# Routing of the last token tile: order of its steps, a top-8 instruction, and other fillers

## The diff under test

For the last tile: the statistics and the scaled rows are taken in halves (VectorE scales one half of the rows), the transposes go to banks 4 and 6, `modulate` signals after each chunk and `router` takes the chunks in the order in which both engines finish them. VectorE runs `choose_experts` of tile 3 before the last `modulate`, and TensorE runs `ranks` of tile 3 before the last router. `choose_experts` finds both maxima in all tiles with one top-8 instruction. The table's void entry is built with one operation in place of two. Fillers: 512, 128 in front of the last transposes become 512; 512, 128 behind them go; 256 stays ahead of tile 3's ranks; and 512, 512, 512 in front of the last ranks become one of 256.

```diff
                 def router(t):
-                    pe.wait_ge(h_act, e + 1)
-                    pe.wait_ge(h_dve, e + 1)
-                    for k in range(KC):
+                    chunks = range(KC)
+                    if t == NT - 1:
+                        chunks = (0, 4, 1, 5, 2, 6, 3, 7)
+                    else:
+                        pe.wait_ge(h_act, 4 * e + 4)
+                        pe.wait_ge(h_dve, 4 * e + 4)
+                    for n, k in enumerate(chunks):
+                        if t == NT - 1:
+                            pe.wait_ge((h_act, h_dve)[k // 4], 4 * e + k % 4 + 1)
...
-                pe.wait_ge(ro_lg, nth(l, ro_lg, NT - 1))
-                keep_warm(5, 512, 128)
-                columns_of_x(l, 1, NT - 1, (4, 1))
-                keep_warm(5, 512, 128)
-                router(NT - 1)
-                pe.wait_ge(hs_ev, nth(l, hs_ev, 2 * (NT - 1)))
-                rows_of_h(NT - 1)
+                keep_warm(5, 512)
+                columns_of_x(l, 1, NT - 1, (4, 6))
                 keep_warm(5, 256)
                 ranks(NT - 2)
+                router(NT - 1)
+                rows_of_h(NT - 1)
                 entries(NT - 2)
-                keep_warm(5, 512, 512, 512)
+                keep_warm(5, 256)
                 ranks(NT - 1)
                 keep_warm(5, 256)
                 entries(NT - 1)
-                pe.wait_ge(x_mid, nth(l, x_mid, 20))
+                pe.wait_ge(hs_ev, nth(l, hs_ev, 2 * NT))
                 mm(ps[:, 4, 96:96 + NE], ones, before[:, NT, :], start=True, stop=True).then_inc(ro_wm, 1)
...
+            def statistics_by_halves(l):
+
+                t, h0, h1 = NT - 1, slice(0, HALF), slice(HALF, D)
+                act.wait_ge(x_mid, nth(l, x_mid, 4 * t + 2))
+                A(xn[t % 2][:, h0], X[:, t, h0], ACT.Square, accum_out=first_half[:, 0:1]).then_inc(st_sq, 1)
+                act.wait_ge(st_sq, nth(l, st_sq, 10))
+                A(first_half[:, 1:2], first_half[:, 0:1], ACT.Identity, bias=epsc[:, :], scale=1.0 / D).then_inc(st_sq, 1)
+                act.wait_ge(x_mid, nth(l, x_mid, 4 * t + 4))
+                A(xn[t % 2][:, h1], X[:, t, h1], ACT.Square, accum_out=stat[:, 0, 1, t:t + 1]).then_inc(st_sq, 1)
+                act.wait_ge(st_sq, nth(l, st_sq, 12))
+                A(stat[:, 1, 1, t:t + 1], stat[:, 0, 1, t:t + 1], ACT.Sqrt, bias=first_half[:, 1:2], scale=1.0 / D).then_inc(st_rt, 1)
...
                 def choose_experts(t):
-                    for q in range(2):
-                        best = top[:, q, t:t + 1]
-                        step(V.tensor_reduce(best, lfm[:, :], AX.X, ALU.max))
-                        step(V.scalar_tensor_tensor(out=lt[:, :], in0=lfm[:, :], scalar=best, in1=falling,
-                                                    op0=ALU.is_ge, op1=ALU.mult))
-                        step(V.tensor_reduce(tidx[:, q, t:t + 1], lt[:, :], AX.X, ALU.max))
+                    step(V.max(best[:, t, :], lfm[:, :]))
+                    for q in (1, 0):
+                        last = V.scalar_tensor_tensor(out=lt[:, q, :], in0=lfm[:, :], scalar=best[:, t, q:q + 1], in1=falling,
+                                                      op0=ALU.is_ge, op1=ALU.mult)
+                    step(last)
+                    for q in range(TOPK):
+                        if q:
+                            step(V.scalar_tensor_tensor(out=lt[:, 1, :], in0=oh[:, 0, t, :], scalar=-128.0, in1=lt[:, 1, :],
+                                                        op0=ALU.mult, op1=ALU.add))
+                        step(V.tensor_reduce(tidx[:, q, t:t + 1], lt[:, q, :], AX.X, ALU.max))
                         step(V.tensor_scalar(oh[:, q, t, :], falling, tidx[:, q, t:t + 1], None, ALU.is_equal))
-                        if q == 0:
-                            step(V.scalar_tensor_tensor(out=lfm[:, :], in0=oh[:, 0, t, :], scalar=-3e30, in1=lfm[:, :],
-                                                        op0=ALU.mult, op1=ALU.add))
...
                 choose_group(NT - 2)
                 root(l, 1, NT - 1).then_inc(st_dg, 1)
-                modulate(l, 1, NT - 1, 1)
+                dve.wait_ge(st_dg, norm_event(l, 1, NT - 1) + 1)
+                V.tensor_scalar(xn[0][:, HALF:D], X[:, NT - 1, HALF:D], stat[:, 2, 1, NT - 1:NT], None, ALU.mult) \
+                    .then_inc(xn_ok, 1)
                 choose_experts(NT - 2)
+                modulate(l, 1, NT - 1, 6)
                 place(NT - 2)
...
-                step(V.tensor_scalar(tabz[:, :, :], found, 0.0, 8192.0, ALU.is_equal, ALU.mult))
-                V.scalar_tensor_tensor(out=tabs[:, :, 0:NE], in0=found, scalar=half_less_1, in1=tabz[:, :, :],
-                                       op0=ALU.add, op1=ALU.add).then_inc(ro_tok, 1)
+                V.tensor_scalar(tabs[:, :, 0:NE], found, -1.0, void_half, ALU.mult, ALU.add).then_inc(ro_tok, 1)
```

More of the change, by code:

```diff
@@ L42 @@
 MAGIC = 12582912.0
+VOID = 8192
 ROWS = TAPS + 3 + 9 + 3 + 2
@@ L92, in constants @@
     token = np.arange(NT)[None, None] * P + i[:, None, None] + 0 * np.arange(TOPK)[None, :, None]
-    entry = np.stack([2 * token + 1, 2 * (TOPK * token + np.arange(TOPK)[None, :, None]) + 1], axis=1)
+    entry = VOID - np.stack([2 * token, 2 * (TOPK * token + np.arange(TOPK)[None, :, None])], axis=1)
     row = np.tile(np.arange(P)[None] % BR, (P, 1))
@@ L96, in constants @@
     group = np.tile(64 - np.arange(NE)[None] // EPG, (P, 1))
-    c["iota"] = f(np.concatenate([row, entry.reshape(P, 2 * TOPK * NT), falling, group, (i // BR)[:, None] - 1], axis=1))
+    c["iota"] = f(np.concatenate([row, entry.reshape(P, 2 * TOPK * NT), falling, group, VOID + (i // BR)[:, None]], axis=1))
     return c
@@ L142, in trunk @@
         group_of = at(iota_, P + 2 * TOPK * NT + NE, NE)
-        half_less_1 = iota_[:, P + 2 * TOPK * NT + 2 * NE:P + 2 * TOPK * NT + 2 * NE + 1]
+        void_half = iota_[:, P + 2 * TOPK * NT + 2 * NE:P + 2 * TOPK * NT + 2 * NE + 1]
         epsc = sb("epsc", [P, 1])
@@ L151, in trunk @@
         stat = sb("stat", [P, 3, 2, NT])
+        first_half = sb("first_half", [P, 2])
         prm_ = sb("prm", [P, CH])
@@ L276, in trunk @@
         lfm = kept(NE)
-        lt = kept(NE)
-        top = kept(2, NT)
+        lt = kept(2, NE)
+        best = kept(NT, 8)
         tidx = kept(2, NT)
@@ L290, in trunk @@
         eden = rt(NT)
-        tabz = rt(2, NE)
         ohw = rt(2 * NT, NE)
@@ L481, in trunk @@
             (fpar_in, 128), (par_in, 224),
-            (st_sq, 10), (st_rt, 10), (st_dg, 10), (n_mm, 20), (h_act, 10), (h_dve, 10),
+            (st_sq, 12), (st_rt, 10), (st_dg, 10), (n_mm, 20), (h_act, 10), (h_dve, 10),
             (cv_mm, 5), (cv_sig, 3), (cv_glu, 2), (cv_tap, 2 * TAPS),
@@ L564, in trunk, with row_banks @@
         GRP = ((0, LS), (LS, T))
+        def row_banks(t):
+            return (2, 3) if t < NT - 1 else (4, 6)
         def tap(m, j):
@@ L874, in _ @@
             pool.wait_ge(mods_ok, 3)
-            pool.wait_ge(h_act, NT)
-            pool.wait_ge(h_dve, NT)
+            pool.wait_ge(h_act, 4 * NT)
+            pool.wait_ge(h_dve, 4 * NT)
             for k in range(KC):
@@ L1070, in columns_of_x @@
                 e = norm_event(l, n, t)
-                pe.wait_ge(xn_ok, e + 1)
+                pe.wait_ge(xn_ok, 11 * l + 5 * n + t + 1 + (n and t == NT - 1))
                 rows = ycomb[t][:, 1, :] if l and n == 0 else xn[t % 2]
@@ L1094, in _ @@
             for t in range(2, NT):
-                pe.wait_ge(h_act, t - 1)
-                pe.wait_ge(h_dve, t - 1)
+                pe.wait_ge(h_act, 4 * (t - 1))
+                pe.wait_ge(h_dve, 4 * (t - 1))
                 columns_of_x(0, 0, t, ((0, 1), (2, 3))[t % 2])
@@ L1118, in tile_modulated @@
                 def tile_modulated(t):
-                    pe.wait_ge(h_act, norm_event(l, 0, t + 1))
-                    pe.wait_ge(h_dve, norm_event(l, 0, t + 1))
+                    pe.wait_ge(h_act, 4 * norm_event(l, 0, t + 1))
+                    pe.wait_ge(h_dve, 4 * norm_event(l, 0, t + 1))
                 if l:
@@ L1384, in router @@
                     e = norm_event(l, 1, t)
-                    pe.wait_ge(h_act, e + 1)
-                    pe.wait_ge(h_dve, e + 1)
-                    for k in range(KC):
+                    chunks = range(KC)
[7 more added lines that the diff above has]
+                            pe.wait_ge((h_act, h_dve)[k // 4], 4 * e + k % 4 + 1)
                         last = mm(ps[:, 1, 36 * t:36 * t + 36], hT[:, k, t * P:(t + 1) * P], wr[:, k, :],
-                                  start=(k == 0), stop=(k == KC - 1))
+                                  start=(n == 0), stop=(n == KC - 1))
                     last.then_inc(ro_mm, 1)
@@ L1410, in rows_of_h @@
                         for i in range(4):
-                            last = tr(ps[:, 2 + q, i * P:(i + 1) * P], hT[:, 4 * q + i, t * P:(t + 1) * P], ident)
```

(41 more changed lines are left out.)

## The computation

```python
h = rmsnorm(x, n2) * (1 + sc2) + sh2
# hier_moe
lc = (t @ rc_w + rc_b).astype(jnp.float32)              # 4 groups
grp = lax.top_k(lc, 1)[1][:, 0]
lf = (t @ rf_w + rf_b).astype(jnp.float32).reshape(N, N_GROUPS, EXPERTS_PER_GROUP)
top_l, top_i = lax.top_k(lf[rows, grp], TOP_K)          # 2 of the 8 in the group
gw = jax.nn.softmax(top_l, axis=-1) * pg[:, None]
eid = grp[:, None] * EXPERTS_PER_GROUP + top_i
order = jnp.argsort(flat_e)                             # tokens sorted by expert, in padded blocks
...
def run(args):
    tok, e = args
    xb = t[tok]
    return (jax.nn.silu(xb @ e_gate[e]) * (xb @ e_up[e])) @ e_down[e]
```

## Where the time went without the edit

| | |
|---|---|
| time, median of 3 (range) | 1454.91 us (1453.15 to 1457.25) |
| profiled execution: its time, its span | 1463.86 us, 1462.0 us |
| TensorE products busy | 1268.9 us (87%) |
| VectorE busy | 696.1 us (48%) |
| ScalarE busy | 330.7 us (23%) |
| mean DMA rate over the span | 245 GB/s |
| chain that ended last | TensorE 63%, DMA 15%, VectorE 13%, issue 3%, ScalarE 3% |

### Profiler output for the unedited kernel

The page is one execution under the profiler, slowest core; times in us unless marked ns, Lnnn a source line. Parts: engine busy times, 40 slices in busy tenths (PEclk is TensorE's granted clock), DMA queues, the critical chain, the costliest instruction groups (busy, mean ns, idle before and its releaser), DMA issues.

```text
span 1462.0 us, 17916 instructions
## 1 busy us (share of the span) xinstructions
PE 1268.9 (87%) x6924; PEld 747.4 (51%) x6924; DVE 696.1 (48%) x1544; ACT 330.7 (23%) x663; POOL 259.1 (18%) x265
## 2 busy tenths in 40 slices
PE   3899998988998989999887999898899988899770
PEld 1456465446555434656443976544555554455440
DVE  3326466556344355464333377553654534344335
ACT  4411114410333112111112411443013411111112
POOL 4210110000101224333321008100000022333220
PEclk9899999999999879999999999999999999999996
DMA  9747430143407889999998551202650489999985
GB/s 349 272 178 266 173 112 1 58 151 151 163 29 270 335 327 389 409 413 390 373 411 338 212 196 27 90 30 81 222 230 29 166 339 419 418 417 418 418 321 221
DMA packets 74679, 358.57 MB, mean 245 GB/s; under 512 B 13325, under 2 KB 22411, under 8 KB 39400
## 3 DMA queue, kind: packets, MB, share of 16 engines
q1 hardware_dynamic: 59164, 324.39, 57.0%
q0 software_dynamic: 12704, 22.03, 4.2%
q10 hardware_dynamic: 2732, 11.08, 1.9%
HBM read 340.36 MB, written 31.23 MB: 254 GB/s over the span
## 4 chain that ended last, share of the span: by engine, by line
PE 63%; DMA 15%; DVE 13%; issue 3%; ACT 3%; POOL 1%; SPq 1%; ACTq 0%; POOLq 0%; DVEq 0%
PE ps L1321 9%; PE ps L1478 8%; PE ps L1493 7%; DMA work<-h_scratch,tabs 6%; PE ps L1243 5%; DMA hT<-in_exp_up 3%; PE ps L1204 3%; PE ps L1113 3%; PE ps L985 2%; PE ps L1150 2%; PE ps L1175 2%; PE ps L1038 2%; PE ps L1347 2%; DMA ring<-in_exp_up 2%; PE ps L1076 2%
## 5 line engine op out<-in xcount | busy, mean ns | idle before, releaser
L1478 PE MATMUL ps<-ring,work 128*64 128x256 f32 x1312 | 154.5, 390 | 7.9 <-DMA ring<-in_exp_up 7.9
L1321 PE MATMUL ps<-ring,yT 128*128 128x512 f32 x320 | 141.6, 596 | 0.0
L1478 PEld LDWEIGHTS ps<-ring,work 128*64 128x64 f32 x1312 | 98.8, 142 | 79.7 <-issue 36.3
L912 POOL DMA_INDIRECT y_scratch<-work,tabs x56 | 66.5, 1187 | 307.1 <-DVE work L2406 307.1
L907 POOL DMA_INDIRECT work<-h_scratch,tabs x60 | 62.2, 1037 | 281.0 <-DVE tabs L2300 255.4
L2086 DVE SCALAR_TENSOR_TENSOR work<-work,prmT 128x655 f32<-128x655 f32 x120 | 97.8, 894 | 0.0
L1321 PEld LDWEIGHTS ps<-ring,yT 128*128 128x128 f32 x320 | 59.3, 190 | 68.7 <-issue 68.6
L1243 PE MATMUL ps<-hT,ring 128*128 128x512 f32 x192 | 88.6, 604 | 1.1 <-DVE ring L2103 1.1
L1851 ACT ACTIVATE work<-ps 64x256 f32<-64x256 f32 x56 | 21.0, 375 | 291.1 <-PE ps L1478 291.0
L1478 PE MATMUL ps<-inv_s,work 128*64 128x256 f32 x304 | 71.4, 389 | 4.2 <-DMA mix_s<-in_exp_up 2.7
L1478 PE MATMUL ps<-mix_s,work 128*64 128x256 f32 x304 | 71.4, 390 | 0.0
(11 more groups left out here) (411 smaller groups left out, 2202.1 us busy)
## 6 DMA issues: line engine op xcount, KB each, us to landing
ring<-in_exp_gate SPq DMA_DIRECT2D x41, 1024.0 KB, 10.0
ring<-in_exp_up SPq DMA_DIRECT2D x41, 1024.0 KB, 13.6
ring<-in_ada_w SPq DMA_DIRECT2D x39, 1024.0 KB, 6.8
tables<-in_exp_down SPq DMA_DIRECT2D x25, 1024.0 KB, 12.8
ring<-in_exp_down SPq DMA_DIRECT2D x22, 1024.0 KB, 11.3
inv_s<-in_exp_gate SPq DMA_DIRECT2D x19, 1024.0 KB, 9.2
mix_s<-in_exp_up SPq DMA_DIRECT2D x19, 1024.0 KB, 12.5
ring<-in_w_in SPq DMA_DIRECT2D x16, 1024.0 KB, 8.8
```

What stands on the lines that cost most here:

```text
L912: pool.indirect_dma_start(Y_half, bass.IndirectOffsetOnAxis(ap=rows.bitcast(U32), axis=0), ye[:, s, :], None, bounds_check=2 * T * TOPK - ...
L1321: done = mm(ps[:, bank, :], yT[:, k, t * P:(t + 1) * P], wo[k // 2][:, k % 2, h * HALF:(h + 1) * HALF], start=(first and k == chunks[0]), ...
L1478: last = mm(ps[BR * q:BR * q + BR, 1, 0:FE], xe[:, s, kb, BR * h:BR * h + BR], w[q][:, k, :], start=(k == 0), stop=(k == KC - 1))
```

## Forecast, written ahead of the run

A serial chain at the end of each layer's routing was taken as the bound: 4.2 us gained per layer, 8.4 in both, less 3 for TensorE's clock, leaving 5.4: 1449.5 us, range 1443.5 to 1455.

## Measured

Change in run time: -0.32%.

| | before | changed |
|---|---|---|
| time, median of 20 runs each (range) | 1454.75 us (1449.50 to 1461.14) | 1450.84 us (1443.94 to 1457.35) |
| ratio, 95% interval | | 0.9968 (0.9957 to 0.9980) |
| profiled execution: its time, its span | 1463.86, 1462.0 us | 1446.13, 1444.1 us |
| TensorE products busy | 1268.9 us | 1247.3 us |
| VectorE busy | 696.1 us | 694.3 us |

A forecast was written before the change was run, and what follows sets the result against it.

The forecast's parts named there:

- The end of the routing is a serial chain: End of each layer's routing: nothing runs beside a serial chain to the first gather; an earlier table shifts nearly everything behind it.
- the weight transfers stop while the chain runs: End of routing: weight transfers stop, the next ones waiting for the first gather; 94 and 61 GB/s behind the table.
- What carries it is the new order: Layer 0, last tile: choice and ranks of tile 3 moved ahead, so placing starts at about 450.4, 3.7 us earlier.
- The last router was not in time: Layer 0: the last router takes chunks as they come and ends at about 450.7 us, in time for the placing.
- Halving the statistics and the scaled rows buys nothing more: Last tile: halved statistics and scaled rows gain nothing more, as VectorE, scaling from about 449.0 us, is the later one.
- The shorter choice and the single table operation take another 0.6 us off: Per layer: choice of experts loses one or two dependent steps, 0.3 us net; the table loses one step, 0.3 us.
- A table ready 4.2 us earlier brings the gather, and all behind it, forward by as much: Behind the table: an earlier table shifts nearly everything behind it, 4.2 us per layer, 8.4 in both.
- The clock takes about 3 us back: Behind the table: with TensorE's clock lower, fillers outlast the gather and first expert products run slow; 3 us taken off.

## Review

### Why the prediction came out as it did

The change gained 3.9 us where 5.4 had been forecast (1450.84 us against 1449.5), so the direction came out, and the time lies inside the stated range. The mechanism was right up to the table. Behind it two terms were wrong, and that they nearly cancelled is luck. Times "behind the mark" are us from the start of tile 3's router.

- *The end of the routing is a serial chain, and the expert transfers behind it wait for its first gather.* Right. In layer 1 the stretch from the resume of these transfers to the end was 285.6 us before and 286.2 after, so that what the resume gains, the kernel gains; for layer 0 this is assumed. The resume came 1.7 us earlier in layer 0 (22.5 to 20.8 us behind the mark) and 2.0 in layer 1 (22.9 to 20.9): 3.7 us, against 3.9 us between the medians. The table was ready 3.4 and 3.7 us earlier, and with it the gather started 1.7 and 2.0 us earlier: this is the main cause of the measured outcome. Not right is that the weight transfers stop while the chain runs. Before the change the DMA engines moved 334 to 375 GB/s in the first 16 us behind the mark in layer 0, and the last of the 4 MB of weights issued at the mark landed 13 us behind it. What they do to the chain was left out.
- *What carries it is the new order: experts of tile 3 chosen while TensorE transposes the last tile, its ranks ahead of the last router; 3.7 us.* Right for the table, and measured 3.4 us in layer 0: the placing of tile 3 starts 7.6 us behind the mark instead of 11.0. The last router was not in time, though: it ended 8.7 us behind the mark and not 7.6, and VectorE waited 0.2 us for it. With this order alone put back the table came 2.7 us later in each layer, the gather 1.0 us, the resume 0.9 and 1.1 us, and the kernel stood at 0.9999 of before (0.9978 to 1.0020). Putting the old order back lost more than the 1.4 us of idling: tile 3's ranks are on the path again, and the granted clock fell to 0.50 ahead of the last ranks.
- *Halving the statistics and the scaled rows buys nothing more, as VectorE is the later one.* Right by the trace of layer 0, though never run alone: the transposes now start 0.8 us behind the end of VectorE's root instead of 1.2 us, but they end 5.35 us behind the mark, and VectorE comes to its scaling only 6.12 us behind it. With the old order put back VectorE came to it 5.4 us behind the mark, and 5.8 before the change, so the earlier rows do buy something that the new order hides.
- *The shorter choice and the single table operation take another 0.6 us off* (with the 3.7 us this adds up to 4.3, where 4.2 was given). The parts are there, but in layer 0 not the sum. The choice of the last tile takes 2.10 us instead of 2.44, and the table's operations 0.28 instead of 0.54. VectorE waits 0.19 us for the last router instead, and the entries take 0.95 us at the lower clock instead of 0.66. From the start of the placing of tile 3 to the table it was 7.60 us before and 7.62 after in layer 0, and 7.61 and 7.28 in layer 1, where the entries took 0.66 us. With the old choice put back the gather started only 0.0 and 0.3 us later.
- *A table ready 4.2 us earlier brings the gather, and all behind it, forward by as much.* This step failed. The table came 3.4 and 3.7 us earlier, the gather only 1.7 and 2.0 us. It has a second condition, the store of the last tile's rows of h. That store was issued 0.6 us earlier and landed no earlier: 17.0 and 16.7 us behind the mark, against 16.9 and 15.8 before, when it was hidden behind the table at 18.6. With that store moved far ahead (from another tile's rows) the gather started 2.0 and 1.7 us earlier, right behind the table, which shows that the store was what held its start. The landing hangs on the 4 MB of weights issued at the mark: between 8 and 12 us behind it they took 1.42 MB, and the store of tile 3, which the last one follows, next to nothing. With half of those weights issued later the last store took 4.6 and 3.8 us instead of 5.8 and 5.6, and the gather started 1.3 and 1.5 us earlier.
- *The clock takes about 3 us back.* This failed too. The granted clock did fall ahead of the table, to 0.77 and 0.88 as the mean from 12 to 16 us behind the mark, and to 0.80 and 0.70 from 16 to 20 us, but all that it cost on the path is the 0.3 us of the entries in layer 0. The fillers behind the table ended before the gather landed, and the first expert's products ran at the full clock in both layers, 3.67 us for 32; before the change they had taken 5.36 us in layer 1. In place of the 3 us taken off for the clock, 3.4 us were lost between the table and the start of the gather, 1.7 in each layer. The store accounts for them at the start of the gather, but not wholly at its end: with the store out of the way the gather of layer 1 landed 1.7 us earlier, while that of layer 0 took 4.92 us instead of 2.86 and landed at the same time, beside other loads.

What stays open: what moves the clock. With the three wide fillers put back the ratio was 0.9987 (0.9963 to 1.0012), which tells neither way, and the clock of layer 0 fell in that kernel and in one without them. The kernel with the old order, and the one with the old order and the early store, ran by their ratios 1.6 and 3.9 us slower than their resume accounts for, of which only the second lies outside the interval; both had a lower mean granted clock (0.962 against 0.967), but whether that is the reason is not shown. The halved statistics, the router by chunks and the single table operation were not run alone.

### What to carry to other kernels

When a chain is made shorter, look for every other condition of what stands at its end, and compute when each is met: the profile before names only the last one. Here the next one was a store that landed only 1.7 us (layer 0) and 2.8 us (layer 1) ahead of the table, though it was issued 6.9 us ahead of it. A store that something waits for should not be issued into the middle of a large prefetch: here its landing hardly moved with the time of its issue, only with the weights ahead of it. Where that prefetch is needed anyway, moving it away only moves the cost, as the 3.7 us longer expert stage of layer 1 shows. Judge such a change by offsets from a common mark in the traces, for two single executions of these kernels differ by more than the whole gain.

### What the runs showed that I had not expected

- The top-8 instruction on 128x32 took 0.19 to 0.20 us in the changed kernel, about as long as a plain reduction of such a row to one maximum in the kernel before (0.17 to 0.19). By the Trainium skill, page "VectorE: DVE Perf Modes", section "First, the fixed hardware budget", the pipe has eight slices because, among others, Max8 needs eight comparators, one in each. The trace agrees in so far as the instruction costs hardly more than one reduction of the same row.
- The granted clock can differ where TensorE's work was the same. In the first 8 us behind the mark TensorE was busy for 7.35 us both in the changed kernel and in the one with the early store; in the next 4 us of layer 0 the clock was 1.00 in the one and 0.60 in the other. With the old choice of experts it was busy for 7.03 us, and the clock was then 0.56 and after that 0.50. With the old order it was busy for 7.82 us, and the clock 0.79 and then 0.50. So the busy time alone did not foretell it.
- A gather of 2.86 us took 4.92 us when it was started 2 us earlier, and so landed at the same time. The weights had landed 2.0 us before it started; beside it moved two loads from `g_scratch` and the parameter loads of layer 0. In layer 1, without the parameter loads, the earlier gather took 3.4 us as before.
